# A transformer layer on 8 cores: three late products by column parts, norms by parts, a new order, stores on two queues

**Profiler page.** The page is one execution under the profiler, slowest core; times in us unless marked ns, Lnnn a source line. Parts: engine busy times, 40 slices in busy tenths (PEclk is TensorE's granted clock), DMA queues, the critical chain, the costliest instruction groups (busy, mean ns, idle before and its releaser), DMA issues.

```text
span 406.3 us, 6916 instructions; the slowest of 8 cores (398.6 to 406.3 us)
## 1 busy us (share of the span) xinstructions
PE 371.9 (92%) x2674; PEld 269.3 (66%) x2674; DVE 208.9 (51%) x450; ACT 157.3 (39%) x410; POOL 25.1 (6%) x34
## 2 busy tenths in 40 slices
PE   6759999999999969997999999999979798999992
PEld 5759998599999969986998555654443253333330
DVE  2876658726878999999264334354173130000003
ACT  3544489777476312243464445644100001201100
POOL 0103000410203000000000000010010000000000
PEclk9557999999999978999599999999996899999997
DMA  7931332311321313338997999988999999999941
GB/s 192 324 138 52 109 107 98 103 53 53 87 71 37 121 52 106 103 105 216 304 325 242 283 325 340 290 302 243 325 332 347 348 302 337 334 349 321 317 163 26
DMA packets 24319, 84.12 MB, mean 207 GB/s; under 512 B 2784, under 2 KB 3424, under 8 KB 24288
## 3 DMA queue, kind: packets, MB, share of 16 engines
q1 hardware_dynamic: 24288, 83.70, 64.6%
HBM read 83.42 MB, written 0.26 MB: 206 GB/s over the span
## 4 chain that ended last, share of the span: by engine, by line
PE 54%; issue 19%; DVE 19%; ACT 5%; DMA 2%; SPq 0%; POOLq 0%; POOL 0%; DVEq 0%; ACTq 0%
PE ps L938 15%; PE ps L1014 13%; PE ps L1194 10%; DVE cacc L1794 3%; DVE lane_x L1958 3%; DVE lane_tmp L1955 2%; PE ps L1173 2%; PE ps L983 2%; PE ps L1129 2%; DVE lane_n L1946 2%; DMA col<-in_cols 2%; PE ps L1219 1%; PE ps L1222 1%; PE ps L1225 1%; PE ps L1064 1%
## 5 line engine op out<-in xcount | busy, mean ns | idle before, releaser
L938 PE MATMUL ps<-hT,whi 128*128 128x264 f32 x512 | 103.7, 300 | 0.7 <-issue 0.5
L938 PEld LDWEIGHTS ps<-hT,whi 128*128 128x128 f32 x512 | 82.8, 197 | 1.9 <-issue 1.1
L938 PE MATMUL ps<-hT,low_wst 128*128 128x264 f32 x256 | 74.9, 292 | 0.0
L938 PEld LDWEIGHTS ps<-hT,low_wst 128*128 128x128 f32 x256 | 50.3, 196 | 0.0
L1794 DVE SCALAR_TENSOR_TENSOR cacc<-cbuf,col,cacc 128x528 f32<-128x528 f32 x48 | 36.8, 768 | 2.5 <-ACT cacc L1412 1.1
L983 PE MATMUL ps<-tail,wst 128*128 128x68 f32 (+1 forms) x176 | 31.1, 308 | 4.9 <-DMA wst<-in_wstream 2.4
L983 PEld LDWEIGHTS ps<-tail,wst 128*128 128x128 f32 x176 | 27.7, 220 | 6.0 <-issue 2.7
L1769 DVE TENSOR_TENSOR low_wst<-wst,whi 128x1024 fp32r<-128x1024 f32 x16 | 20.0, 1251 | 15.0 <-ACT whi L1340 14.8
L1520 ACT ACTIVATE stage<-ps 128x512 f32<-128x512 f32 (+1 forms) x12 | 6.9, 576 | 51.1 <-PE ps L1014 51.1
L2000 DVE TENSOR_TENSOR hid<-sgate,ps 128x256 f32<-128x256 f32 (+1 forms) x6 | 2.4, 399 | 43.6 <-ACT sgate L1536 43.6
L1340 ACT ACTIVATE whi<-wst 128x1024 fp32r<-128x1024 f32 x17 | 18.0, 1056 | 0.0
(11 more groups left out here) (330 smaller groups left out, 660.1 us busy)
## 6 DMA issues: line engine op xcount, KB each, us to landing
wst<-in_wstream SPq DMA_DIRECT2D x50, 512.0 KB, 5.4
more_h<-in_wstream SPq DMA_DIRECT2D x32, 512.0 KB, 11.3
more_kv<-in_wstream SPq DMA_DIRECT2D x24, 512.0 KB, 8.7
more_u<-in_wstream SPq DMA_DIRECT2D x11, 512.0 KB, 8.1
more_work<-in_wstream SPq DMA_DIRECT2D x10, 512.0 KB, 15.5
more_kdec<-in_wstream SPq DMA_DIRECT2D x9, 512.0 KB, 8.2
more_att<-in_wstream SPq DMA_DIRECT2D x6, 512.0 KB, 12.7
more_whi<-in_wstream SPq DMA_DIRECT2D x4, 512.0 KB, 12.9
```

Of the source, the lines that this page charges most:

```text
L938: mm = nc.tensor.matmul(dst, w, v[:, k, at:at + n], start=start and m == 0, stop=stop and m == 2)
```

**Timings so far.**

| | before |
|---|---|
| time, median of 2 runs | 419.84 us |
| profiled execution, its own time | 408.18 us |
| its span, slowest core (0) | 406.3 us, granted clock 0.930 |
| spans of the 8 cores | 398.6 to 406.3 us |
| medians of the dies | 403.8 and 403.2 us, clock 0.940 and 0.940 |
| DMA | 84.12 MB, mean 207 GB/s |

**Computes.**

```python
def _token_mixer(h, ...):
    proj = h @ w_in + b_in
    ...
    ya = _sliding_window_sink_attention(...)
    yb = _gated_deltanet(...)
    merged = jax.nn.sigmoid(mga) * (ya @ w_branch_a) + jax.nn.sigmoid(mgb) * (yb @ w_branch_b)
    return merged @ w_out + b_out

def _swiglu_ffn(h, w_ffn_in, w_ffn_out):
    gate, up = jnp.split(h @ w_ffn_in, [FFN_HIDDEN], axis=-1)
    return (jax.nn.silu(gate) * up) @ w_ffn_out

def reference(...):
    ...
    h = _layernorm(h, ln_in_g, ln_in_b)
    mix = _token_mixer(h, ...)
    h = _layernorm(ALPHA * h + mix, ln1_g, ln1_b)
    h = _layernorm(ALPHA * h + _swiglu_ffn(h, ...), ln2_g, ln2_b)
    return h[:, CHUNK:]
```

**Modification.** "wb", "out" and "f2" become two groups each: part 0 holds the left 256 columns of both 512-column halves, part 1 the right 256. A block of such a group holds two tiles of 128 inputs, so that the number and the size of the blocks stay the same. "out" part 0 starts on the first half of merged. The statistics and the norms go by the same parts, 256 columns each in place of 512. Filler products ahead of three more steps are provided with counts of 0, and those ahead of the norm's transposes go from 10 to 8. ORDER and INPUT are new strings (ORDER is cut below), and three tables name the engine of some early steps anew. The residual's scaling (L2082) moves from the start of "out" to the start of "wb". The upper partitions' two results are stored by the sync engine's queue, the lower ones' by the scalar engine's.

```diff
--- before.py
+++ after.py
...
-STATS_BY = "DDDD"
-XHAT_BY = "ADDD"
-TAP_BY = "AAAAAADDDAAAADDA"
+STATS_BY = "DDDA"
+XHAT_BY = "DDDA"
+TAP_BY = "AAADDAAAAAAAAAAA"
 TRI_BY = "DDDDDDDDDD"
...
 B_GROUPS = B_GQ + GH
-GROUPS = [(name, 0, KT) for name in ("aq", "gz", "mgb", "mga", "wa", "wb", "out")]
-GROUPS += [("f1", i, KT) for i in range(F1_GROUPS)] + [("f2", 0, FT)]
+GROUPS = [(name, 0, KT) for name in ("aq", "gz", "mgb", "mga", "wa")]
+GROUPS += [(name, part, KT) for name in ("wb", "out") for part in range(2)]
+GROUPS += [("f1", i, KT) for i in range(F1_GROUPS)] + [("f2", part, FT) for part in range(2)]
 NG = len(GROUPS)
...
+IN_PARTS = ("wb", "out", "f2")
+PART = GW // 2
...
     name, i, kts = GROUPS[n]
-    return kts // 2 if (name, i) == ("f1", F1_LAST) else kts
+    return kts // 2 if name in IN_PARTS or (name, i) == ("f1", F1_LAST) else kts
...
 HEAD_GROUPS = range(2)
+PARTS = [slice(0, PART), slice(PART, GW)]
 ATT_STEPS = 4
 FOLD_LAG = 2
-BUSY_MIX, BUSY_NORM = 6, 10
-INPUT = "s0 x0 t0z30 s1 a01 x1 a00 s2 t1 h0 a11 a10 h1 x2 t2 l1 a20z1 s4 a21 m0 w0 h2 w1 m1 l2 x4 t4 a40 h4 l4 s3 w2 p00 p01 x3 t3 a31 b0 a30 l0 h3 p10 l3 p11 c00 w3 b1 w4 c10 I C"
+BUSY_O, BUSY_Y, BUSY_MERGED, BUSY_MIX, BUSY_NORM = 0, 0, 0, 6, 8
+INPUT = "s0 x0 t0z30 s1 a01 a00 x1 s2 t1 a10 a11 h1 h0 x2 s4 t2z1 a20z1 l1 a21z4 m0z2 w0 m1 h2 w1 l2 x4 t4 a40 h4 l4 s3 w2 x3 p00 l0 p01 t3 a31 a30 b0 h3 p10 l3 p11 c00 I w3 c10 C w4 b1"
 INPUT_KINDS = {"s": "stats", "x": "xhat", "t": "turn", "a": "affine", "h": "hi", "l": "lo", "m": "metamix",
...
-    todo = []
-    for n in range(GROUP_AT["wb", 0], NG):
-        name, i, _ = GROUPS[n]
-        for k in range(blocks_of(n)):
-            todo.append(("grp", n, k))
-            if k + 1 == FOLD_LAG and GROUPS[n - 1][0] not in UNFOLDED and name != "out":
-                todo.append(("fold", n - 1))
-        todo.append(("grpend", n))
-        if name == "wb":
-            todo.append(("fold", n))
-        elif name == "out":
-            todo += [("mix", LN1), ("norm1",)]
-    return todo + [("mix", LN2), ("norm2",)]
-ORDER = "m4 f2 m4 f m2 f m4 f4 m5 f m f2 m2 f m f m3 f m3 f ..."
+    def blocks(name, i, *ks):
+        return [("grp", GROUP_AT[name, i], k) for k in ks]
+    def end(name, i):
+        return [("grpend", GROUP_AT[name, i])]
+    def fold(name, i):
+        return [("fold", GROUP_AT[name, i])]
+    todo = blocks("wb", 0, 0, 1) + fold("wa", 0) + blocks("wb", 1, 0, 1) + blocks("wb", 0, 2, 3) + end("wb", 0)
+    todo += blocks("wb", 1, 2) + fold("wb", 0) + blocks("wb", 1, 3) + end("wb", 1)
+    todo += blocks("out", 0, 0, 1) + fold("wb", 1) + blocks("out", 1, 0, 1)
+    todo += blocks("out", 0, 2, 3) + end("out", 0) + blocks("out", 1, 2, 3) + end("out", 1)
+    todo += [("mix", LN1), ("norm1", 0), ("norm1", 1)]
+    for i in range(F1_GROUPS):
+        for k in range(blocks_of(GROUP_AT["f1", i])):
+            todo += blocks("f1", i, k)
+            if k + 1 == FOLD_LAG and i:
+                todo += fold("f1", i - 1)
+        todo += end("f1", i)
+    for i in range(2):
+        for k in range(FT // 2):
+            todo += blocks("f2", i, k)
+            if k + 1 == FOLD_LAG and not i:
+                todo += fold("f1", F1_LAST)
+        todo += end("f2", i)
+    return todo + [("mix", LN2), ("norm2", 0), ("norm2", 1)]
+ORDER = "m4 f2 m f m9 f5 m2 f m3 f m2 f m f m2 f m2 f3 m f  ..."
...
+assert all(PLACE[step] <= PLACE["turn", META_TILE] for step in ZEROS)
...
         elif what == "norm1":
-            pool(at, "h1T")
+            pool(at, "h1T", rest[0])
     return use
...
         rows_landed = sem("rows_landed")
+        lower_stored = sem("lower_stored")
         ident_landed = sem("ident_landed")
...
-            return ps[:, use["fold", n][0], :].rearrange("p (k t) -> p k t", t=OWN)
+            return ps[:, use["fold", n][0], 0:P * turned_tiles(n)].rearrange("p (k t) -> p k t", t=OWN)
...
-        def h1_view():
-            return ps[:, use["h1T",][0], :].rearrange("p (k t) -> p k t", t=OWN)
+        def turned_tiles(n):
+            name, i, _ = GROUPS[n]
+            return f1_tiles(i) if name == "f1" else GT // 2 if name in IN_PARTS else GT
+        def part_tiles(part):
+            return slice(4 * part, 4 * part + 4)
+        def h1_view(part):
+            return ps[:, use["h1T", part][0], 0:PART].rearrange("p (k t) -> p k t", t=OWN)
...
                 load_block(b)
-            sp.wait_ge(late_normed, 2)
-            for h in range(2):
-                sp.dma_start(out[:, GW * h:GW * (h + 1)], res[OWN * h:OWN * (h + 1), :]).then_inc(out_stored, 16)
+            for part in range(2):
+                sp.wait_ge(late_normed, 2 + part + 1)
+                sp.dma_start(out[:, PARTS[part]], res[0:OWN, PARTS[part]]).then_inc(out_stored, 16)
             sp.wait_ge(out_stored, 2 * 16)
...
                         wait_taken(pe, "pv", NUNITS - 1)
-                    if name == "out":
-                        pe.wait_ge(mg_ready, 1)
-                    if name == "f1" and i == 0:
-                        wait_taken(pe, "h1T")
-                if name == "wb" and k % 4 == 0:
-                    wait_taken(pe, "f", LAST, k // 4)
-                if name == "f2" and k % GT == 0:
-                    wait_taken(pe, "fold", GROUP_AT["f1", k // GT])
+                    if (name, i) == ("wb", 0):
+                        keep_busy(BUSY_Y, "acc", n)
+                    if (name, i) == ("out", 0):
+                        keep_busy(BUSY_MERGED, "acc", n)
+                if name == "wb" and i == 0 and k % 2 == 0:
+                    wait_taken(pe, "f", LAST, k // 2)
+                if name == "out" and k % 2 == 0:
+                    pe.wait_ge(mg_ready, k // 2 + 1)
+                if (name, i) == ("f1", 0) and k % 4 == 0:
+                    wait_taken(pe, "h1T", k // 4)
+                if (name, i) == ("f2", 0) and k % 2 == 0:
+                    wait_taken(pe, "fold", GROUP_AT["f1", k // 2])
                 wait_landed(pe, b)
...
                 acts = {"wa": ya, "wb": y, "out": merged, "f1": h1, "f2": hid}.get(name, own)
-                per = KT // blocks_of(n) if name == "f1" else 1
+                per = GROUPS[n][2] // blocks_of(n)
                 wide = GW // per
...
                 bank = use["fold", n][0]
-                for j in range(f1_tiles(i) if name == "f1" else GT):
+                for j in range(turned_tiles(n)):
                     at = slice(P * j, P * (j + 1))
...
-            def turn_h1():
-                wait_free(pe, "h1T")
-                bank = use["h1T",][0]
-                pe.wait_ge(late_normed, 1)
-                for j in range(GT):
+            def turn_h1(part):
+                wait_free(pe, "h1T", part)
+                bank = use["h1T", part][0]
+                pe.wait_ge(late_normed, part + 1)
+                for j in range(GT // 2):
                     at = slice(P * j, P * (j + 1))
-                    mm = nc.tensor.transpose(ps[:, bank, at], hs[:, at], ident)
+                    mm = nc.tensor.transpose(ps[:, bank, at], hs[:, PARTS[part]][:, at], ident)
                 mm.then_inc(filled[bank], 1)
...
                 elif what == "delta":
+                    if at == ["f", LAST, 0]:
+                        keep_busy(BUSY_O, *at)
                     delta(*at)
...
                 elif what == "norm1":
-                    keep_busy(BUSY_NORM, "h1T")
-                    turn_h1()
+                    if at[0] == 0:
+                        keep_busy(BUSY_NORM, "h1T", 0)
+                    turn_h1(at[0])
...
                 bank = use["acc", n][0]
-                wide = P * f1_tiles(i) if name == "f1" else GW
+                wide = P * turned_tiles(n)
                 nc.scalar.activation(stage[:, n % 2, 0:wide], ps[:, bank, 0:wide], ACT.Copy).then_inc(taken[bank], 1)
...
                 elif what == "norm1":
-                    wait_filled(act, "h1T")
-                    nc.scalar.activation(h1[:], h1_view(), ACT.Copy).then_inc(taken[use["h1T",][0]], 1)
+                    wait_filled(act, "h1T", at[0])
+                    nc.scalar.activation(h1[:, part_tiles(at[0])], h1_view(at[0]),
+                                         ACT.Copy).then_inc(taken[use["h1T", at[0]][0]], 1)
+                elif what == "norm2":
+                    act.wait_ge(late_normed, 2 + at[0] + 1)
+                    act.dma_start(out[:, GW:][:, PARTS[at[0]]], res[OWN:P, PARTS[at[0]]]).then_inc(lower_stored, 16)
+            act.wait_ge(lower_stored, 2 * 16)
...
-            def own_stats(i):
+            def own_stats(i, part):
                 src = norm_tile(i)[0]
-                step(nc.vector.bn_stats(st6[:, i, 0, :], src[:]))
-                nc.vector.bn_aggr(mv[:, i, :], st6[:, i, 0:1, :]).then_inc(mix_ready, 1)
+                step(nc.vector.bn_stats(st6[:, i, part, :], src[:, PARTS[part]]))
+                if part:
+                    nc.vector.bn_aggr(mv[:, i, :], st6[:, i, :, :]).then_inc(mix_ready, 1)
...
```

(42 more changed lines are left out.)

**Forecast.** Behind the delta rule TensorE's stream of products was taken to bound the kernel; 2.9 + 1.5 + 1.4 + 1.15 = 7 us less, counted down from 419.84 us, gave 412.5 us, within 403 to 418.

**Effect.** The kernel now needs 1.6% less time.

The time after is 0.9842 of the time before, 95% interval 0.9806 to 0.9878; the means behind this ratio are 407.8 and 401.4 us, 6.4 us less. Over all runs the medians are 418.29 us before (407.27 to 439.58, 10 runs) and 400.95 us after (400.21 to 411.78, 11 runs).

What follows compares the result with a forecast made beforehand.

Steps and rivals of the forecast that it cites:

- Hole between the branch product: Between "wb" and "out": 3.3 us with only transposes running; parts let "out" begin almost at once, about 2.9 us less.
- Clock over the output product: Products of "out": without the hole ahead, the clock should stay up, 8.69 us falling to 7.1, 1.5 us less.
- The new order: First 300 us: not costable from the rows, given zero with some 4 us either way.
- a few microseconds won on TensorE would stay won: Late weight stream: last blocks arrive before they are needed, so a few microseconds gained on TensorE should stay gained.
- Norm by parts: First norm, last sum to first "f1" product: half of sum, statistics, norm and copy move under part 1, 1.4 us less.
- End: After "f2": half of sum and statistics give 0.65 us, separate store queues 0.5 us, together 1.15 us less.
- the 0.5 of the prediction: Stores at the end: each queue issues its own, where one took 1.15 us for both; 0.5 us less.
- Blocks of 256 columns: Late products by parts: blocks keep number and size, and 256-column products are assumed to cost the same per block.

**Why the prediction came out as it did.**

The prediction was 7 us less, by early starts, a clock that stays up, norms by parts and an earlier end. Measured were 6.4 us less by the ratio (0.9842 of 407.8) and 7.1 us by the spans of the profiled runs (406.3 to 399.2). The direction and the size of the gain held; 1.6% lies within the 2% to which the prediction gave its largest chance, 0.53. The absolute number did not hold: 400.95 us were measured, below the 403 to 418 us stated, since 412.5 us was counted down from 419.84 us, where the runs behind the ratio took 407.8. Two of the steps behind the sum missed, in ways that cancelled, and that they cancelled was luck.

**Main cause.** The column parts of the late products and norms. With the old order put back and the parts kept, the kernel took 402.1 us at a ratio of 0.9851, which is 6.1 us less, of 6.4 in all; with the new order alone one run took 405.8 us against 407.5 to 409.9 before, about 2 us. The two overlap and do not add. Before the change the slowest core was one of five that ran part of its late stretches at half clock, at the cost of 4.5 us beside the three that kept the full clock. From VectorE's first step on the delta rule's last output to the first feed-forward product the slowest core of the changed kernel takes 6.0 us less: 4.3 us of work and waits that a full-clock core paid for too (3.4 of it behind the first branch product, where the parts act), and 1.7 of those 4.5 us of clock. The end gives 1.0 us more.

**Hole between the branch product (the product with w_branch_b) and the output product (with w_out): 2.9 us predicted, about 2.0 measured.** At full clock on both sides the stretch from the first product of the one to the first of the other fell from 11.18 to 8.61 us (the latter on four cores with the old order put back, and on six whose clock fillers kept up), 2.57 us, of which the second pair of transposes, now inside the output product, takes 0.53 to 0.57 back. With the early start alone undone, TensorE idled 1.66 us in place of 0.23. The mechanism was right and the term too large by 0.9 us: the transposes of the parts still stand in TensorE's stream, two of them under the branch product and two under the output product.

**Clock over the output product: 1.5 us predicted, 1.6 measured, by a cause that is not shown.** Its last six blocks took 5.33 us after the change and all eight cores ran that stretch alike, where five had lost 14.94 - 13.35 = 1.6 us. The prediction said that the hole brings the clock down. Before the change the same 2.70 us of idleness left three cores at full clock, those whose clock had been full in the hole before; the five that began the output product at half clock had also come back at half clock there. With the new order alone, where the idleness is 2.33 us, one of six cores fell to half clock. With "out" made to wait again for the whole of merged, in the changed kernel and also with the old order, TensorE idled 1.66 us and the clock stayed at full on six of six cores, also on those that had come back at half clock from the hole before. So the hole alone does not decide; its length and what ran before it both remain possible, and this is open. That the parts suffice is shown: with the old order they had full clock there on eight of eight cores, four of which had come back at half clock from the hole before.

**The new order: priced at zero, and this is the step that failed in its mechanism.** It was taken to act in the first 300 us and to be independent of the late part. It does two things. It moves the last two blocks of the attention branch's product ahead of the wait for the delta rule's last output: the stretch from VectorE's first step on that output to the first branch product shrank from 10.97 to 7.93 us on the slowest core. But TensorE's hole in it grew from 2.81 to 5.32 us, and now all eight cores come back at half clock and lose 1.5 to 2.8 us in the branch product (10.06 to 11.37 us, against 8.61 on cores whose clock was kept up). From slowest to slowest core of the two profiled runs the order brought an estimated 3.3 us (3.04, and 0.25 of an earlier start) and cost 2.1 (2.8 us of half clock there in place of 0.7), 1.2 net, which about made up for the 0.9 us that the hole gave too little. The second thing is that it brings the weights in earlier: 310 to 322 GB/s on the eight cores between 240 and 280 us, in place of 295 to 308. The prediction held that a few microseconds won on TensorE would stay won because the weights end before they are needed. In the changed kernel that is so (61.3 us from the first feed-forward product to the last sum on all eight cores). With the old order and the parts it fails: five of eight cores caught up with the weights, and that stretch took up to 66.1 us, with 2.5 us of waiting on the core that lost most, and a granted clock of 0.82 from 385 to 390 us. In the chip's time little of this shows, 0.4 us between the two orders, less than the intervals resolve, since the cores that lost most were those that were ahead.

**Norm by parts: 1.4 us predicted, 1.4 measured** (6.16 to 4.72 us from the last sum to the first feed-forward product). **End: 1.15 us predicted, 0.96 measured**; with the stores alone put back the end took 0.4 us longer (7.40 in place of 7.01 us), not the 0.5 of the prediction. The prediction took each queue to be done sooner than the one queue that took 1.15 us for both stores. But each of the two queues still issues two stores, one right behind the other (1.14 and 1.30 us), so two queues save no issue time and only the earlier first issue counts. The Trainium skill, in "DMA: Bandwidth & Descriptors", "Anatomy of one DMA — SWDGE (gpsimd) path", puts most of the fixed part of about 2.0 us of a DMA that GpSimd issues down to the receipt of the write, and that part does not grow with the size. The stores here are issued by the sync and the scalar engine, and their times fit such a fixed part: 64 KB took 2.1 and 2.3 us from issue to landing on the two queues, 128 KB 2.3 us before.

**Blocks of 256 columns: assumed to cost the same per block, and they do**: six blocks of the output product took 5.33 us, as six blocks of the branch product did before in whole columns, and the feed-forward products with what stands between them 61.33 us against 61.23.

**What to carry to other kernels.**

Cut a product by columns where a copy, a transpose or a norm stands behind it, and let the next product begin on the first part: here it costs nothing per block, and 3.4 us of holes closed. Read the trace of every core before you price such a change: when some cores run a stretch at half clock, they set the time of the whole chip, and a remedy that cures six of eight changes nothing (401.5 us in place of 401.4 with fillers in the hole). And before counting time won on one engine, ask when the weight stream ends: with the old order four cores that got ahead of it gave 2.4 to 4.8 us back.

**What the runs showed of the hardware.**

- The same hole of 2.81 us, in which TensorE waits for the delta rule's last output, in the same program and the same execution, brought TensorE back at half clock on five cores and at full clock on three; behind a hole of 5.32 us all eight came back at half clock. The Trainium skill, in "TensorE: Matmul & The Clock Gate", "What's actually happening", has the clock halved to 1.2 GHz after idleness. These traces agree in kind: a block took 1.92 us behind the hole on core 0 and 1.03 on core 5, and with fillers in the 5.32 us hole the clock stayed up on six of eight cores. On the other two it fell although TensorE idled there only 0.65 and 0.72 us at a time; why is open.
- The half clock can decide more than the wait that comes before it: 4.5 us between two cores of one program, where the wait itself was equal.
- The same idleness of 2.70 us ahead of the output product was crossed at full clock by the three cores that had kept it before, while the other five began the product at half clock; why is open.
- In the profiled executions the spread of the cores shrank with the change, from 7.7 us (398.6 to 406.3) to 1.8 (397.4 to 399.2), without any exchange between them: the fastest span fell by 1.2 us and the slowest by 7.1.
